# A two-layer decoder trunk on one core: bias rows spread in two transfers, a store moved ahead of a weight group, the indexer a unit later

## The chip, the cores and the metric

One core of a Trainium2 chip runs the whole kernel. The metric is the device time of one execution in microseconds (us); lower is better. TensorE is the matrix engine, VectorE, ScalarE and GpSimd work on rows of 128 partitions, and SyncE here does nothing but issue DMAs. In the views the engines are PE (PEld: its weight loads), DVE, ACT, POOL and SP.

## The reference, cut to what matters

Input 512 tokens x 1024, two layers, four kinds of attention side by side (A, B, C, D; four heads each), all in float32.

```python
u = rms_norm(h, norm_pre[layer]); proj = u @ w_in[layer]        # 512x1024 @ 1024x4136
# C: the indexer chooses 128 keys for each query
logit = einsum('bqhd,bsd->bqhs', q_idx, k_idx) * 32 ** -0.5      # 8 heads of 32
score = einsum('bqhs,bqh->bqs', relu(logit), w_idx) * 8 ** -0.5
score = where(keys <= t, score, NEG_INF)                         # the mask
_, idx = lax.top_k(score, 128)
# D: two softmax maps of width-32 heads, bias by distance, a = p[0] - lam * p[1]
# B: three dilated windows merged; A: latent attention; each branch is gated by SiLU
y = concat(A, B, C, D) @ w_out[layer]; h = h + rms_norm(y, norm_post[layer])
```

One table of position biases (32 buckets, 12 head columns) serves both layers. B, C and D read it by the distance of query and key.

## The kernel before

**Units.** The combined projection is cut into 16 weight groups (`GROUPS`, lines 48 to 65) of 256 columns or fewer, and four groups of `w_out`. A group is computed in units: a feature unit is 128 columns by 512 tokens (`bank<-uT,w`), a token unit (groups cv, dv, bv) 128 tokens by 256 columns. A unit is 24 matmuls, since each float32 operand is split in a high and a low part of a narrower type and three products are added (`three`, line 1217). Units write one of two work banks in turn (line 1185), and a work bank must have been read before the next but one unit.

**Weight groups.** Three slots hold them. SyncE loads group g + 3 once group g was used up (`load_group`, line 549). ScalarE makes the high part of a loaded group (line 737), GpSimd the low part in four pieces (line 697), and TensorE waits for it ahead of the group's first unit (line 1257). Behind which step of the order the conversion of a group stands on ScalarE and GpSimd is worked out by `convert_steps` (line 333): it counts a cost over the steps that follow the freeing of the slot (2 for a feature unit, 1 for a token unit, 1 for aup and pv) and stops at `CONVERT_AFTER`, 4 unless a group is named. On ScalarE it stands directly behind its step's own work.

**The order.** Every engine walks the same list `SEQUENCE` and does its share of each step, in order. `layer_steps` (line 120) builds one layer's list from tables. Around the change it is, in both layers:

```
unit cq 0, cq 1, qi 0, qi 1, dq 0, idx 0, dq 1, idx 1, dv 0, idx 2, dv 1, idx 3, dv 2, idx 4, dv 3, idx 5,
dk 0, idx 6, idx 7, topk 4 rounds, dk 1, topk 3 rounds, gd 0, scores 0 (maps 0, 1), topk 2 rounds, gd 1,
scores 0 (maps 2 to 4), gb 0, scores 0 (5, 6), topk 1, ...
```

**The indexer.** The groups qi, dq and dk go by another way than the rest: ScalarE copies the unit's high part to `staging` (line 822), VectorE writes the low part beside it (line 1033), SyncE stores both to `parts_dram` (line 637) and reloads them in three pieces, stacked over 96 partitions, as `qidx` or `dqk` (line 626; `STACK_AT` gives the step of each reload). A reload waits for its store, so SyncE stands there. Step idx h (line 1271): TensorE computes head h's logits for three query blocks in the three score banks (line 1283), ScalarE applies relu (line 832), and VectorE adds each, times its weight, to `select`, both inputs in SBUF (line 1046); head 0 adds the mask. Head 0 waits for the reload of qi 0, head 4 for that of qi 1 (line 1280). Then come 48 top-k rounds on VectorE (MAX8 and MATCH_REPLACE8, lines 967 and 968), spread over later steps; the first waits for all the sums.

**Scores.** Step scores j a b does maps a to b - 1 of head-job j (D's heads first, eight maps each). TensorE writes one of three score banks (line 1302 for D), and may write the fourth map only after VectorE has read the first (`score_bank`, line 1194; `shifted`), which adds the bias strip and takes the maximum (line 1074). The first scores of D wait for the reloads of dq 0 and dk 0 (line 1289).

**Bias rows.** TensorE makes a 13 x 640 table (12 heads and the mask), VectorE copies it out, and at unit cq 1 SyncE stores it to DRAM, waits, spreads it to 13 strips of 128 x 512 in one DRAM to DRAM transfer, waits for that, and loads the mask (lines 601 to 610). Only then does it load the next group and go on to the store of qi 0. Strips of D are loaded at idx 0, the others at later norms. All DMAs go through SyncE's one queue.

Of the kernel before, what the change touches and what calls it, by code (L numbers as in the profile page):

```python
# [21 lines left out]
P = 128  # L22
DEPTH, SEQ, DM = 2, 512, 1024
NB = SEQ // P
KC = DM // P
HD = 64
HEADS = 4
# [7 lines left out]
TABLE_W = SEQ + P  # L35
# [4 lines left out]
for _n, _w in (("cq", 192), ("ckv", 128), ("kr", 32), ("ga", 256), ("bq", 256), ("bk", 256), ("bv", 256),  # L40
# [27 lines left out]
NG = NGI + NGO  # L68
GO_W = DM // NGO
GW = 264  # L70
GI = {g[0]: i for i, g in enumerate(GROUPS)}
WIDTH = [sum(w for _, w in g[1]) for g in GROUPS] + [GO_W] * NGO
SLOTS = 3
# [3 lines left out]
TOPK_ROUNDS = 3 * TOPK // 8  # L77
BRANCHES = "DBCA"
JOBS = [(b, h) for b in BRANCHES for h in range(HEADS)]
NJ = len(JOBS)  # L80
# [24 lines left out]
]  # L105


TOPK_START = (4, 3)
TOPK_SLOT = [(2, 0, 0, 1, 0), (0, 1, 1, 1, 1), (0, 0, 2, 1, 0), (3, 0, 2, 0, 0), (1, 0, 0, 2, 2), (1, 1, 3, 0, 2),
             (2, 1, 5, 3, 1)]  # L110

NORM_FIRST = (5, 16,)
SCORES_FIRST = (1, 2, 14, 15, 16, 17,)
TURN_LATE = (7, 9,)
MIX_AT = {9: (6,), 11: (7,), 13: (3, 2), 14: (4,), 15: (5,), 17: (0,)}
FILL_AT = (7, 7, 7, 8)
SQUARES_AT, AUP_HEAD_AT = 8, 9


def layer_steps():  # L120

    feat = lambda g: [("unit", g, 0), ("unit", g, 1)]
    idx = lambda a, b: [("idx", h) for h in range(a, b)]
    rounds = [0]

    def topk(n):
        a = rounds[0]
        rounds[0] = min(a + n, TOPK_ROUNDS)
        return [("topk", a, rounds[0])] if rounds[0] > a else []


    st = HEAD_UNITS + feat("cq") + feat("qi")
    st += [("unit", "dq", 0)] + idx(0, 1) + [("unit", "dq", 1)] + idx(1, 2) + [("unit", "dv", 0)]
    st += idx(2, 3) + [("unit", "dv", 1)] + idx(3, 4) + [("unit", "dv", 2)] + idx(4, 5)
    st += [("unit", "dv", 3)] + idx(5, 6) + [("unit", "dk", 0)] + idx(6, 7) + idx(7, 8)
    st += topk(TOPK_START[0]) + [("unit", "dk", 1)] + topk(TOPK_START[1]) + [("unit", "gd", 0)]
    extra = {0: [("unit", "gd", 1), ("unit", "gb", 0)], 1: [("unit", "gb", 1), ("unit", "ckv", 0)],
             2: [("unit", "bq", 0), ("unit", "bq", 1)], 3: [("unit", "bk", 0), ("unit", "bk", 1)],
             4: [("unit", "cqq", 0)], 5: [("unit", "cqq", 1), ("unit", "ck", 0), ("unit", "ck", 1)],
             6: [("unit", "bv", 0), ("unit", "bv", 1), ("unit", "bv", 2), ("unit", "bv", 3), ("unit", "gc", 0)],  # L150
             7: [("unit", "gc", 1)], 8: [("unit", "ga", 0)], 9: [("unit", "ga", 1)],
             10: [("aup", 0), ("aup", 1), ("aturn", 0)],
             11: [("aup", 2), ("aturn", 1), ("aup", 3), ("aturn", 2), ("aturn", 3)]}
    late = []
    for j in range(NJ + 2):
        n = MAPS[j] * NB if j < NJ else 0
        ex = extra.get(j, [])
        r = TOPK_SLOT[j] if j < len(TOPK_SLOT) else (TOPK_ROUNDS, 0, 0, 0, 0)
        half = (len(ex) + 1) // 2
        cut = (0, 2, 5, 7, 8) if n > NB else (0, 2, 4) if ex else (0, 2, 4)  # L160
        part = [[("scores", j, a, b)] if n else [] for a, b in zip(cut, cut[1:])] + [[], []]
        norm = [("norm", j - 1)] if 0 < j <= NJ else []
        turns = [("turn", j - 1, kb) for kb in range(NB)] if norm else []

        if j == 7:
            st += topk(TOPK_ROUNDS)
        st += [("fill", 8 + i) for i, slot in enumerate(FILL_AT) if slot == j]
        st += norm + part[0] if j in NORM_FIRST else part[0] + norm
        st += late
        late = []  # L170

        if j >= NJ:
            st += [("ya", j - NJ)]
        if not ex:
            st += part[1]
        if j - 3 in (1, 3):
            st += [("dscale", (j - 3) // 2)]
        st += topk(r[0])
        for e in ex[:half]:
            st += [e] + topk(r[1])  # L180
        if j - 3 >= HEADS and j % 2:
            st += [("pv", PV_OF[j - 3])]
        if ex:
            st += part[1] + turns[:2] if j in SCORES_FIRST else turns[:2] + part[1]
        if j - 3 in (1, 3):
            st += [("dnorm", (j - 3) // 2)]
        st += topk(r[2])
        for e in ex[half:]:
            st += [e] + topk(r[1])
        st += part[2]  # L190
        st += [("mix", k) for k in MIX_AT.get(j, ())]
        if 2 <= j < 2 + HEADS:
            st += [("pv", j - 2)]
        st += topk(r[3])
        if j == NJ:
            st += turns[:2] + [("ya", 2)] + turns[2:]
        else:
            rest = turns[2:] if ex else turns
            if j in TURN_LATE:
                rest, late = rest[:-2], rest[-2:]  # L200
            st += rest
        st += part[3]
        if j - 2 in (1, 3):
            st += [("dsquares", (j - 2) // 2)]
        st += topk(r[4])
        st += {SQUARES_AT: [("squares_a",)], AUP_HEAD_AT: [("aup_head",)]}.get(j, [])
    st += [("mix", 1)]
    assert rounds[0] == TOPK_ROUNDS
    return st


# [115 lines left out]


LOW_KS = 2
CONVERT_AFTER = {3: 3, 5: 5}  # L330


def convert_steps():
# [17 lines left out]
def trunk(nc, x, w_in, w_out, norm_pre, norm_post, mla_q_norm, mla_kv_norm, mla_w_uq, mla_w_ukv,  # L351
# [7 lines left out]
    with ExitStack() as ctx:  # L359
# [171 lines left out]
        def jobs_scored(l, j):  # L531

            return l * NSJ + S_AT[j + 1]
# [14 lines left out]
        def _(sp):  # L548
# [45 lines left out]
            load_group(2)  # L594
            STRIP_ROW = {"B": 0, "C": 4, "D": 8}

            def load_strip(dst, row):
                return sp.dma_start(dst, strips_dram[row])

            for l, step in SEQUENCE:  # L600
                if (l, step) == (0, ("unit", "cq", 1)):

                    sp.wait_ge(table_copied, 1)
                    sp.dma_start(table_dram, table[:]).then_inc(table_stored, 16)
                    sp.wait_ge(table_stored, 16)
                    shifts = bass.AP(tensor=table_dram.tensor, offset=table_dram.offset + P - 1,
                                     ap=[[TABLE_W, 13], [-1, P], [1, SEQ]])
                    sp.dma_start(strips_dram, shifts).then_inc(strips_stored, 16)
                    sp.wait_ge(strips_stored, 16)
                    load_strip(mask[:], 12).then_inc(mask_loaded, 16)  # L610
                if step in STACK_AT:


                    s = STACK_AT[step]
                    name, c = STACKED[s]
                    if s == 0 and l > 0:
                        sp.wait_ge(h_stored, 16 * NB * l)
                    if c == 1 and name != "qi":

                        sp.wait_ge(scores_ready, l * NS + NS_IDX // (2 if name == "dq" else 1))  # L620
                    sp.wait_ge(parts_stored[s % 2], 16 * (3 * l + s // 2 + 1))
                    for r, part in enumerate((0, 1, 0) if name == "dk" else (0, 0, 1)):
                        rows = slice(DQK * r, DQK * (r + 1))
                        dst = qidx[rows, 4 * c:4 * c + 4, :] if name == "qi" else dqk[c][rows, int(name == "dk"), :, :]
                        src = parts_dram[s % 2, :, part, :].rearrange("(m p) t -> p m t", p=DQK)
                        sp.dma_start(dst.bitcast(F32), src).then_inc(stack_loaded[s], 16)
                g = group_ended_by(step)
                if g is not None:
                    load_group(l * NG + g + SLOTS)
                if step[0] == "unit" and step[1:] in STACKED:  # L630

                    s = STACKED.index(step[1:])
                    wait_unit_emptied(sp, l * NU + UNIT_AT[step])
                    before = 6 * l + s - 2
                    if before >= 0:
                        sp.wait_ge(stack_loaded[before % 6], 16 * STACK_DMAS * (before // 6 + 1))
                    sp.dma_start(parts_dram[s % 2], staging[:, s % 2].bitcast(F32)).then_inc(parts_stored[s % 2], 16)
                if step == ("idx", 0):
                    for h in range(HEADS):
                        if l > 0:  # L640
                            sp.wait_ge(shifted, jobs_scored(l - 1, 8 + h))
                        load_strip(strips[:, h, :], STRIP_ROW["D"] + h).then_inc(strips_loaded[h], 16)
                if step[0] == "norm" and JOBS[step[1]][0] in "DB":

                    j = step[1]
                    h = JOBS[j][1]
                    sp.wait_ge(shifted, jobs_scored(l, j))
                    load_strip(strips[:, h, :], STRIP_ROW[BRANCHES[j // HEADS + 1]] + h
                               ).then_inc(strips_loaded[h], 16)
                if step == ("norm", 3):  # L650
# [821 lines left out]
```

## Time and profile before

| what | value |
|---|---|
| median of 2 runs | 733.65 us (733.58 to 733.71) |
| profiled execution | 732.52 us |
| its span, first to last instruction | 730.6 us |
| mean granted TensorE clock | 0.97 |
| busy: TensorE, weight load, VectorE, ScalarE, GpSimd | 92%, 75%, 59%, 45%, 33% |

The busy shares are of the span. The weight loads overlap the matmuls. The granted clock is a share of 2.4 GHz; 0.50 is the 1.2 GHz level. Times in the rows below count from the span's start.

### The profile page before, as it was taken

The numbers are of one execution on the slowest core, as the hardware profiler recorded it, in microseconds if no ns is written. First come the engines' busy times: TensorE is split into PE (matmuls) and PEld (weight loads), VectorE is DVE, ScalarE is ACT, GpSimd is POOL, SyncE is SP. The second block draws the span as 40 slices with busy tenths as digits, with TensorE's granted clock in tenths as the row PEclk, the third lists the DMA queues.
The fourth block names the chain that finished last, engine by engine and source line by source line (L and its number), as shares of the span: only waits on it lengthen the run. The fifth ranks groups of instructions, "written<-read, shape, count | busy, mean of one in ns | idle before, by whom it ended". The sixth has DMA issues, their size and how long they took to land. (4 is left out here: it accounts for less than half of the span.)

```text
span 730.6 us, 10470 instructions
## 1 busy us (share of the span) xinstructions
PE 674.4 (92%) x3836; PEld 544.9 (75%) x3836; DVE 432.1 (59%) x1067; ACT 329.8 (45%) x750; POOL 241.6 (33%) x208
## 2 busy tenths in 40 slices
PE   3996999999999999789998999999999999988996
PEld 2884977787888764458997888778788876444896
DVE  4211497889789655551182148887988975556114
ACT  4422453565333636751434344456434354665121
POOL 1343334253236632000535344425323564200030
PEclk9998999999999989989999999999999998998999
DMA  8367975423222210303353487743322221030202
GB/s 267 82 238 230 254 195 143 135 82 104 73 73 73 73 57 1 116 0 116 88 154 108 123 259 229 196 116 101 102 73 73 73 74 58 0 116 1 80 26 98
DMA packets 66754, 81.48 MB, mean 112 GB/s; under 512 B 10720, under 2 KB 52320, under 8 KB 66703
## 3 DMA queue, kind: packets, MB, share of 16 engines
q1 hardware_dynamic: 66703, 80.81, 36.3%
q8 instruction: 31, 0.51, 0.3%
q14 instruction: 20, 0.16, 0.1%
HBM read 70.28 MB, written 13.93 MB: 115 GB/s over the span
## 5 line engine op out<-in xcount | busy, mean ns | idle before, releaser
L697 POOL TENSOR_TENSOR w_low<-w_raw,w_high 128x512 fp32r<-128x512 f32 (+2 forms) x156 | 198.9, 1307 | 396.1 <-ACT w_high L737 396.1
L1219 PE MATMUL bank<-uT,w_high 128*128 128x512 f32 x400 | 160.8, 402 | 0.0
L1221 PE MATMUL bank<-uT,w_low 128*128 128x512 f32 x400 | 159.2, 398 | 0.0
L1220 PE MATMUL bank<-uT,w_high 128*128 128x512 f32 x400 | 159.1, 398 | 0.0
L841 ACT ACTIVATE probs<-probs,negmax 128x128 f32<-128x128 f32 (+3 forms) x160 | 89.0, 558 | 92.8 <-DVE negmax L1074 92.5
L1219 PEld LDWEIGHTS bank<-uT,w_high 128*128 128x128 f32 x400 | 76.2, 190 | 18.4 <-issue 1.0
L1221 PEld LDWEIGHTS bank<-uT,w_low 128*128 128x128 f32 x400 | 76.0, 190 | 18.0
L1220 PEld LDWEIGHTS bank<-uT,w_high 128*128 128x128 f32 x400 | 76.0, 190 | 16.5
L737 ACT ACTIVATE w_high<-w_raw 128x2048 fp32r<-128x2048 f32 (+2 forms) x40 | 74.7, 1867 | 29.1 <-DMA w_raw<-in_w_out 23.8
L1219 PE MATMUL bank<-w_high,mix 128*128 128x256 f32 x256 | 72.4, 283 | 1.0 <-DVE mix L1159 1.0
L1221 PE MATMUL bank<-w_high,mix 128*128 128x256 f32 x256 | 71.6, 280 | 0.0
L1220 PE MATMUL bank<-w_low,mix 128*128 128x256 f32 x256 | 71.6, 280 | 0.0
L1325 PE MATMUL bank<-ident,probs 128*128 128x128 f32 x320 | 49.8, 285 | 13.2 <-ACT turned L854 8.9
L1219 PE MATMUL bank<-w_high,uT 128*128 128x256 f32 (+1 forms) x192 | 56.4, 294 | 6.0 <-issue 4.3
L1325 PEld LDWEIGHTS bank<-ident,probs 128*128 128x128 f32 x320 | 36.4, 144 | 27.1 <-ACT turned L854 11.9
L854 ACT ACTIVATE turned<-bank 128x512 f32<-128x512 f32 (+3 forms) x128 | 48.4, 430 | 18.0 <-PE bank L1325 17.1
L1220 PE MATMUL bank<-w_low,uT 128*128 128x256 f32 (+1 forms) x192 | 55.1, 287 | 0.0
L1221 PE MATMUL bank<-w_high,uT 128*128 128x256 f32 (+1 forms) x192 | 55.0, 287 | 0.0
L967 DVE MAX8 best<-select 128x8 f32<-128x512 f32 (+2 forms) x96 | 53.6, 558 | 1.9
L968 DVE MATCH_REPLACE8 select<-best,select 128x512 f32<-128x512 f32 (+2 forms) x96 | 52.1, 543 | 0.0
L1219 PEld LDWEIGHTS bank<-w_high,mix 128*128 128x128 f32 x256 | 48.2, 188 | 1.8 <-DVE mix L1159 1.4
L1074 DVE CUSTOM_DVE_ANT_0 probs<-bank,strips 128x128 f32<-128x128 f32 (+1 forms) x104 | 45.1, 471 | 6.6 <-PE bank L1221 5.4
(145 smaller groups left out, 1081.5 us busy)
## 6 DMA issues: line engine op xcount, KB each, us to landing
w_raw<-in_w_in SPq DMA_DIRECT2D x28, 1024.0 KB, 5.5
w_raw<-in_w_out SPq DMA_DIRECT2D x8, 1024.0 KB, 5.0
parts_dram<-staging SPq DMA_DIRECT2D x12, 512.0 KB, 5.9
strips<-strips_dram SPq DMA_DIRECT2D x24, 256.0 KB, 4.9
dqk<-parts_dram SPq DMA_DIRECT2D x24, 256.0 KB, 4.5
hX<-in_x SPq DMA_DIRECT2D x8, 512.0 KB, 5.9
strips_dram<-table_dram SPq DMA_DIRECT2D x1, 3328.0 KB
qidx<-parts_dram SPq DMA_DIRECT2D x12, 256.0 KB, 4.5
```

Of the source, the lines that this page charges most:

```text
L697: ins = nc.gpsimd.tensor_tensor(w_low[:, s, ks, 0:w], w_raw[:, s, ks, 0:w], w_high[:, s, ks, 0:w].bitcast(F32), ALU.subtract)
L737: nc.scalar.activation(w_high[:, g % SLOTS, :, 0:w], w_raw[:, g % SLOTS, :, 0:w], ACT.Copy).then_inc(w_high_done, 1)
L841: nc.scalar.activation(pr, pr, ACT.Exp, bias=negmax[:, j % 4, m, q:q + 1], scale=-1.0, accum_out=sums[:, j % 4, m, q:q + 1]).then_inc(exp_ ...
L854: nc.scalar.activation(turned[j % 2][:, TOFF[kb]:TOFF[kb] + w], bank[:, TURN + t % 2, 0:w], ACT.Copy).then_inc(turn_emptied, 1)
L967: after(nc.vector.max(best[:], row))
L968: after(nc.vector.match_replace(row, best[:], row, MARK))
L1074: nc.vector.tensor_tensor_reduce(sl, bank[:, SCORE + n % 3, 0:WID[q]], bias, -1.0, 3.0e38, ALU.add, ALU.min, negmax[:, j % 4, m, q:q + 1]) ...
L1219: nc.tensor.matmul(out_ap, lh, rh, start=start, stop=False)
L1220: nc.tensor.matmul(out_ap, lh, rl, start=False, stop=False)
L1221: return nc.tensor.matmul(out_ap, ll, rh, start=False, stop=stop)
L1325: ins = nc.tensor.transpose(bank[:, TURN + t % 2, (q - kb) * P:(q - kb + 1) * P], buf[:, POFF[q] + kb * P:POFF[q] + (kb + 1) * P], ident[:])
```

## The change

It writes a layer's order out as text. Against the order that the tables gave, it differs in one stretch, in both layers:

```
unit cq 0, cq 1, qi 0, qi 1, dq 0, dq 1, idx 0, dv 0, idx 1, dv 1, idx 2, dv 2, idx 3, dv 3, idx 4, dk 0,
idx 5, idx 6, dk 1, idx 7, topk 4 rounds, gd 0, topk 3 rounds, scores 0 (maps 0, 1), ...
```

From there on it is step for step the same. `CONVERT_AFTER` gets 6 for group 4 (dv): its conversion stands behind dq 0 instead of qi 1; all others stay where they were, group 5 behind dv 0, group 7 behind dk 1. In layer 0 the rows are spread in two transfers, 8 to 12 (D and the mask) at cq 1 without a wait behind it, 0 to 7 at idx 4; the mask is loaded at qi 1, and the first wait for the second transfer stands at norm 0. In both layers the load of group 4 moves from cq 1 to behind the store of qi 0.

```diff
@@ -105,107 +105,42 @@
-TOPK_START = (4, 3)
...
+SCHEDULE = """
+    unit cq 0, unit cq 1, unit qi 0, unit qi 1, unit dq 0, unit dq 1, idx 0, unit dv 0, idx 1, unit dv 1, idx 2
+    unit dv 2, idx 3, unit dv 3, idx 4, unit dk 0, idx 5, idx 6, unit dk 1, idx 7, topk 4, unit gd 0, topk 3
+    scores 0 0 2, topk 2, unit gd 1, scores 0 2 5, unit gb 0, scores 0 5 7, topk 1, scores 0 7 8
...
+"""
 
 
 def layer_steps():
...
-    st = HEAD_UNITS + feat("cq") + feat("qi")
-    st += [("unit", "dq", 0)] + idx(0, 1) + [("unit", "dq", 1)] + idx(1, 2) + [("unit", "dv", 0)]
-    st += idx(2, 3) + [("unit", "dv", 1)] + idx(3, 4) + [("unit", "dv", 2)] + idx(4, 5)
-    st += [("unit", "dv", 3)] + idx(5, 6) + [("unit", "dk", 0)] + idx(6, 7) + idx(7, 8)
-    st += topk(TOPK_START[0]) + [("unit", "dk", 1)] + topk(TOPK_START[1]) + [("unit", "gd", 0)]
...
+    st = list(HEAD_UNITS)
+    rounds = 0
+    for words in SCHEDULE.replace("\n", ",").split(","):
+        words = words.split()
+        if not words:
+            continue
+        step = tuple(int(w) if w.isdigit() else w for w in words)
+        if step[0] == "topk":
+            step = ("topk", rounds, rounds + step[1])
+            rounds = step[2]
+        st.append(step)
+    assert rounds == TOPK_ROUNDS
     return st
@@ -327,7 +262,7 @@
 
 
 LOW_KS = 2
-CONVERT_AFTER = {3: 3, 5: 5}
+CONVERT_AFTER = {3: 3, 4: 6, 5: 5}
 
 
 def convert_steps():
@@ -594,6 +529,12 @@
             load_group(2)
             STRIP_ROW = {"B": 0, "C": 4, "D": 8}
 
+            def spread_rows(a, b):
+
+                shifts = bass.AP(tensor=table_dram.tensor, offset=table_dram.offset + a * TABLE_W + P - 1,
+                                 ap=[[TABLE_W, b - a], [-1, P], [1, SEQ]])
+                sp.dma_start(strips_dram[a:b], shifts).then_inc(strips_stored, 16)
+
             def load_strip(dst, row):
                 return sp.dma_start(dst, strips_dram[row])
 
@@ -603,11 +544,13 @@
                     sp.wait_ge(table_copied, 1)
                     sp.dma_start(table_dram, table[:]).then_inc(table_stored, 16)
                     sp.wait_ge(table_stored, 16)
-                    shifts = bass.AP(tensor=table_dram.tensor, offset=table_dram.offset + P - 1,
-                                     ap=[[TABLE_W, 13], [-1, P], [1, SEQ]])
-                    sp.dma_start(strips_dram, shifts).then_inc(strips_stored, 16)
+                    spread_rows(STRIP_ROW["D"], 13)
+                if (l, step) == (0, ("unit", "qi", 1)):
+
                     sp.wait_ge(strips_stored, 16)
                     load_strip(mask[:], 12).then_inc(mask_loaded, 16)
+                if (l, step) == (0, ("idx", 4)):
+                    spread_rows(0, STRIP_ROW["D"])
                 if step in STACK_AT:
 
 
@@ -625,7 +568,7 @@
                         src = parts_dram[s % 2, :, part, :].rearrange("(m p) t -> p m t", p=DQK)
                         sp.dma_start(dst.bitcast(F32), src).then_inc(stack_loaded[s], 16)
                 g = group_ended_by(step)
-                if g is not None:
+                if g is not None and step != ("unit", "cq", 1):
                     load_group(l * NG + g + SLOTS)
                 if step[0] == "unit" and step[1:] in STACKED:
 
@@ -635,6 +578,8 @@
                     if before >= 0:
                         sp.wait_ge(stack_loaded[before % 6], 16 * STACK_DMAS * (before // 6 + 1))
                     sp.dma_start(parts_dram[s % 2], staging[:, s % 2].bitcast(F32)).then_inc(parts_stored[s % 2], 16)
+                if step == ("unit", "qi", 0):
+                    load_group(l * NG + GI["cq"] + SLOTS)
                 if step == ("idx", 0):
                     for h in range(HEADS):
                         if l > 0:
@@ -645,6 +590,8 @@
                     j = step[1]
                     h = JOBS[j][1]
                     sp.wait_ge(shifted, jobs_scored(l, j))
+                    if l == 0 and j == 0:
+                        sp.wait_ge(strips_stored, 32)
                     load_strip(strips[:, h, :], STRIP_ROW[BRANCHES[j // HEADS + 1]] + h
                                ).then_inc(strips_loaded[h], 16)
                 if step == ("norm", 3):
```

## Rows read from the trace of the kernel before

**Rows 1.** The page's engine table: busy time, share of the span, instructions.
```profile
PE 674.4 (92%) x3836; PEld 544.9 (75%) x3836; DVE 432.1 (59%) x1067; ACT 329.8 (45%) x750; POOL 241.6 (33%) x208
```

**Rows 2.** TensorE's waits: engine, line, what it waited for: us in total, times, longest.
```profile
PE bank L1283 <- DMA qidx<-parts_dram: 6.9, 1, 6.9
...
PE bank L1302 <- DVE negmax L1074: 2.6, 3, 1.2
```

**Rows 3.** Timeline, TensorE, layer 0: start us, us, instruction, [idle before <- releaser].
```profile
70.61 1.30 PE L1283 MATMUL bank<-kidx,qidx 96*128 96x512 f32 x3 [6.93 <-DMA qidx<-parts_dram]
```

**Rows 4.** Timeline, SyncE's queue, layer 0.
```profile
39.91 0.93 SPq L608 DMA_DIRECT2D strips_dram<-table_dram  x1
56.01 0.36 SPq L598 DMA_DIRECT2D mask<-strips_dram  x1
...
56.88 0.58 SPq L637 DMA_DIRECT2D parts_dram<-staging  x1
63.70 1.28 SPq L626 DMA_DIRECT2D qidx<-parts_dram  x3
```

**Rows 5.** Windows, layer 0: length, PE, PEld, DVE, ACT, POOL busy, PEclk, DMA share, GB/s.
```profile
63.70:66.40 2.70, 0.00 (x0) 0.00 (x0) 0.69 (x1) 1.18 (x2) 1.93 (x2) 0.99 0.48 133
66.40:76.60 10.20, 5.99 (x15) 4.86 (x16) 1.68 (x3) 1.25 (x3) 3.00 (x3) 0.50 0.78 226
79.54:82.91 3.37, 3.37 (x29) 3.32 (x27) 2.27 (x4) 1.75 (x4) 0.00 (x0) 1.00 1.02 392
```

**Rows 6.** Timeline, VectorE, layer 0.
```profile
53.24 0.69 DVE L1033 SCALAR_TENSOR_TENSOR staging<-bank,staging 128x512 fp32r<-128x512 f32 x1 [3.66 <-ACT staging L822]
```

**Rows 7.** Timeline, SyncE's queue, layer 1.
```profile
413.43 0.34 SPq L637 DMA_DIRECT2D parts_dram<-staging  x1
416.10 1.28 SPq L626 DMA_DIRECT2D qidx<-parts_dram  x3
417.62 0.39 SPq L558 DMA_DIRECT2D w_raw<-in_w_in  x1
418.98 0.34 SPq L637 DMA_DIRECT2D parts_dram<-staging  x1
426.61 1.26 SPq L626 DMA_DIRECT2D qidx<-parts_dram  x3
```

**Rows 8.** Timeline, ScalarE, layer 1.
```profile
423.25 0.60 ACT L822 ACTIVATE staging<-bank 128x512 fp32r<-128x512 f32 x1 [3.22 <-PE bank L1221]
...
429.46 0.60 ACT L822 ACTIVATE staging<-bank 128x512 fp32r<-128x512 f32 x1 [4.47 <-PE bank L1221]
...
456.86 0.60 ACT L822 ACTIVATE staging<-bank 128x512 fp32r<-128x512 f32 x1 [3.90 <-PE bank L1221]
457.35 1.91 ACT L737 ACTIVATE w_high<-w_raw 128x2048 fp32r<-128x2048 f32 x1
462.35 0.60 ACT L815 ACTIVATE gate<-bank 128x512 f32<-128x512 f32 x1 [3.09 <-PE bank L1221]
...
468.16 0.60 ACT L815 ACTIVATE gate<-bank 128x512 f32<-128x512 f32 x1 [0.52 <-PE bank L1221]
```

**Rows 9.** Timeline, GpSimd, layer 1.
```profile
420.11 5.06 POOL L697 TENSOR_TENSOR w_low<-w_raw,w_high 128x512 fp32r<-128x512 f32 x4 [4.85 <-ACT w_high L737]
...
445.42 5.98 POOL L697 TENSOR_TENSOR w_low<-w_raw,w_high 128x512 fp32r<-128x512 f32 x4 [4.37 <-ACT w_high L737]
```

**Rows 10.** Timeline, VectorE, layer 1.
```profile
430.70 1.67 DVE L1046 SCALAR_TENSOR_TENSOR select<-probs,wi,select 128x512 f32<-128x512 f32 x3
...
445.86 4.40 DVE L1046 SCALAR_TENSOR_TENSOR select<-probs,wi,select 128x512 f32<-128x512 f32 x3 [1.75 <-ACT probs L832]
...
450.78 3.68 DVE L1046 SCALAR_TENSOR_TENSOR select<-probs,wi,select 128x512 f32<-128x512 f32 x6
...
460.57 0.69 DVE L1033 SCALAR_TENSOR_TENSOR staging<-bank,staging 128x512 fp32r<-128x512 f32 x1
...
466.32 0.28 DVE L1074 CUSTOM_DVE_ANT_0 probs<-bank,strips 128x128 f32<-128x128 f32 x1
```

More of the change, by code:

```diff
@@ L105 @@
 ]
-TOPK_START = (4, 3)
[L109 to L117, printed above, removed]
-def layer_steps():
[L132 to L139, printed above, removed]
-    st = HEAD_UNITS + feat("cq") + feat("qi")
-    st += [("unit", "dq", 0)] + idx(0, 1) + [("unit", "dq", 1)] + idx(1, 2) + [("unit", "dv", 0)]
-    st += idx(2, 3) + [("unit", "dv", 1)] + idx(3, 4) + [("unit", "dv", 2)] + idx(4, 5)
-    st += [("unit", "dv", 3)] + idx(5, 6) + [("unit", "dk", 0)] + idx(6, 7) + idx(7, 8)
-    st += topk(TOPK_START[0]) + [("unit", "dk", 1)] + topk(TOPK_START[1]) + [("unit", "gd", 0)]
[L147 to L208, printed above, removed]
@@ new lines @@
+SCHEDULE = """
+    unit cq 0, unit cq 1, unit qi 0, unit qi 1, unit dq 0, unit dq 1, idx 0, unit dv 0, idx 1, unit dv 1, idx 2
+    unit dv 2, idx 3, unit dv 3, idx 4, unit dk 0, idx 5, idx 6, unit dk 1, idx 7, topk 4, unit gd 0, topk 3
+    scores 0 0 2, topk 2, unit gd 1, scores 0 2 5, unit gb 0, scores 0 5 7, topk 1, scores 0 7 8
+    scores 1 0 2, norm 0, unit gb 1, topk 1, scores 1 2 5, turn 0 0, turn 0 1, topk 1, unit ckv 0, topk 1, scores 1 5 7, topk 1, turn 0 2, turn 0 3, scores 1 7 8, topk 1
+    scores 2 0 2, norm 1, unit bq 0, scores 2 2 5, turn 1 0, turn 1 1, topk 2, unit bq 1, scores 2 5 7, pv 0, topk 1, turn 1 2, turn 1 3, scores 2 7 8
+    scores 3 0 2, norm 2, topk 3, unit bk 0, turn 2 0, turn 2 1, scores 3 2 5, topk 2, unit bk 1, scores 3 5 7, pv 1, turn 2 2, turn 2 3, scores 3 7 8, dsquares 0
+    scores 4 0 2, norm 3, dscale 0, topk 1, unit cqq 0, turn 3 0, turn 3 1, scores 4 2 4, dnorm 0, pv 2, topk 2, turn 3 2, turn 3 3, topk 2, norm 4
+    scores 5 0 2, topk 1, unit cqq 1, topk 1, unit ck 0, topk 1, turn 4 0, turn 4 1, scores 5 2 4, topk 3, unit ck 1, topk 1, pv 3, turn 4 2, turn 4 3, dsquares 1, topk 2
+    scores 6 0 2, norm 5, dscale 1, topk 2, unit bv 0, topk 1, unit bv 1, topk 1, unit bv 2, topk 1, turn 5 0, turn 5 1, scores 6 2 4, dnorm 1, topk 5, unit bv 3, topk 1, unit gc 0, turn 5 2, turn 5 3, fill 8, fill 9, fill 10
+    scores 7 0 2, norm 6, unit gc 1, pv 4, turn 6 0, turn 6 1, scores 7 2 4, fill 11
+    scores 8 0 2, norm 7, turn 6 2, turn 6 3, unit ga 0, turn 7 0, turn 7 1, scores 8 2 4, turn 7 2, turn 7 3, squares_a
+    scores 9 0 2, norm 8, unit ga 1, pv 5, turn 8 0, turn 8 1, scores 9 2 4, mix 6, aup_head
+    scores 10 0 2, norm 9, turn 8 2, turn 8 3, aup 0, aup 1, turn 9 0, turn 9 1, scores 10 2 4, aturn 0, turn 9 2, turn 9 3
+    scores 11 0 2, norm 10, aup 2, aturn 1, aup 3, pv 6, turn 10 0, turn 10 1, scores 11 2 4, aturn 2, aturn 3, mix 7, turn 10 2, turn 10 3
+    scores 12 0 2, norm 11, scores 12 2 4, turn 11 0, turn 11 1, turn 11 2, turn 11 3
+    scores 13 0 2, norm 12, scores 13 2 4, pv 7, mix 3, mix 2, turn 12 0, turn 12 1, turn 12 2, turn 12 3
+    scores 14 0 2, norm 13, scores 14 2 4, mix 4, turn 13 0, turn 13 1, turn 13 2, turn 13 3
+    scores 15 0 2, norm 14, scores 15 2 4, pv 8, mix 5, turn 14 0, turn 14 1, turn 14 2, turn 14 3, norm 15, ya 0, turn 15 0, turn 15 1, ya 2, turn 15 2, turn 15 3, ya 1, pv 9, mix 0, mix 1
```

## The prediction

> **What bounds the kernel now.** I read the page's engine table first, then TensorE's waits, then the timeline about the longest of them, then the clock in windows. The reader is to see that TensorE is busy 92% of the span [rows 1], so that a change pays or costs only what it takes from, or adds to, TensorE's idle and slow time. After the start-up the longest single idle stretch is one of 6.9 us, once, in layer 0: the indexer's head 0 waits for `qidx` [rows 2, 3]. SyncE's timeline names the chain behind it [rows 4]. SyncE issues the 13-row spread at 39.9, stands until 56.0 for it, and only then loads the mask, the weight group and stores the projection (56.88); that store lands at 63.7, its reload is issued there, and head 0 starts at 70.61. TensorE had nothing left at 70.61 - 6.93 = 63.7. The stall costs more than its length: the granted clock is 1.00 until 66.4 and 0.50 (the 1.2 GHz level) from 66.4 to 76.6, of which TensorE is busy 5.99 us [rows 5]. At 2.4 GHz that work takes half, so 3.0 us more are lost. The stall is worth 6.9 + 3.0 = 9.9 us.
>
> **Part 1: the SyncE queue and head 0 in layer 0.** The spread of D's four rows and the mask is 5 of 13 rows: 15.2 x 5/13 = 5.8 us after its issue (40.8), landed near 47, and SyncE doesn't stand for it. The projection's store waits only for VectorE's copy (53.24 + 0.69 = 53.9 [rows 6]) and leaves at 54.0, now ahead of group 4. With nothing in front it lands like its fellows in 3 to 6 us, at 57 to 60; the reload of three times 256 KB stands behind the 1 MiB weight group. From layer 1: 0.75 + 1 + 0.5 MiB issued from 416.10 on were through at 426.61 [rows 7], 4.7 us per MiB. So group 4, mask and reload (2 MiB) are through by 56.6 + 9.4 = 66 at the latest. Head 0 now comes one unit later, at 63.7 + 5.5 = 69.2. It is ready with 3 us to spare: the 9.9 us go.
>
> **Part 2: group 4's conversion, both layers.** It moves from behind unit qi 1 to behind dq 0 (the due cost 6 instead of 4). In layer 1, whose trace is clean: ScalarE copies dq 0 at 423.25 [rows 8], 0.5 later starts the conversion, 1.9 us as that at 457.35, so to 425.65; GpSimd's low half takes 5.06 [rows 9], to 430.8. TensorE wants dv 0 after dq 1 (5.5) and head 0 (0.7, from 429.46 - 423.25 = 6.2 for both), at 429.3. It waits 1.5 us, a wait that isn't there before. Its load is no later than that: issued behind qi 0's store (413.43 [rows 7]) near 414, it is through by 420. Per layer +1.5, so +3.0 in all; between 0 (GpSimd's hand-over earlier than I read) and 2.5 each.
>
> **Part 3: heads 0 to 7 a unit later, both layers.** The number of unit and head matmuls is the same; 0.7 us of waiting between two heads behind dk 0 stays, as heads 5 and 6 now stand there as 6 and 7 did. What changes is VectorE. Before, head 7's three sums end at 450.78 + 3.68 = 454.5, two us ahead of the end of dk 1, and the top-k rounds start at once [rows 10]. Now head 7 stands behind dk 1. On ScalarE two things of step dk 1 come ahead of its relu: the copy and group 7's conversion (1.91, at 457.35 [rows 8]; it is due at dk 1 in both kernels, but before had head 7 ahead of it). Count from ScalarE's copy of dk 1, T (456.86 before): copy 0.5, conversion 1.9, first relu 0.6 with 0.1 of hand-over, 3.1. The three sums then run beside GpSimd's low half of group 7. What that costs is seen at 445.86, where GpSimd was busy (445.42, 5.98 us): 4.40 us for three, against 1.67 for the three at 430.70 with GpSimd idle [rows 9, 10]. Sums to 7.5. Four rounds take 460.57 - 454.46 = 6.1: 13.6. The gate of gd 0, 0.6: 14.2. Three rounds, 466.32 - 460.57 less 0.6 each for the copy of dk 1 and the gate around them, 4.55: 18.75. The first score map 0.28: T + 19.0.
> TensorE can't start the fourth score map (scores 0, map 3) before that, since it needs the bank of the first. It gets there at T + 0.7 (head 7) + 5.5 (gd 0) + 5.8 (two maps, gd 1; 468.16 - 462.35) + 0.1 = T + 12.1. Before, the map was done at 466.6 = T + 9.7 and wanted at T + 11.4: 1.7 us of slack, which hid everything that the rounds cost. Now it is a stall of 6.9 us in each layer. Queued behind it on TensorE are gb 0 and all the rest of the layer, so nothing returns it: 2 x 6.9 = +13.8. VectorE itself then has two more rounds and waits for gb 0 again, as it does before, so the lateness doesn't grow. Bounds of the stall: 4.2 if GpSimd doesn't slow the sums (1.67), 8 if each sum waits for a whole GpSimd piece, a quarter of 5.06 [rows 9]: 3 x 1.27 + 1.67 = 5.5 us, or of 5.98, 6.2.
> The Trainium skill (SBUF — State Buffer, Who interferes with whom) says that a VectorE instruction with two SBUF inputs and a GpSimd one that reads SBUF contend for shared ports, and that the loser waits for the whole of the other's instruction. By that the sums come nearer to 5.5 than to 4.4, the two stalls to 8 us each, and the time to 749; the measured row has 4.40.
>
> **Part 4: the second spread in layer 0.** Eight rows enter the queue at idx 4, ahead of dk 0's store, whose reload scores 0 needs. The queue is one behind the other, so I add up what it holds from 54.0. Store, group 4, mask, reload, group 5, qi 1's store: 4 MiB at up to 4.7 us, through at 70 to 73. Reload and dq 0's store, 1.25 MiB: 76 to 79. Reload, group 6, dq 1's store, 2.25 MiB: 86.5 to 89. There SyncE gets on, issues a reload, group 7 and, near 89, the spread; with the strips (1 MiB, at the 392 GB/s of 79.54 to 82.91 [rows 5] 2.7 us) they are through up to group 7 at 97 to 100. A lone store lands in 2.7 (413.43 to 416.10 [rows 7]), so some 2 of the 15.2 us are no throughput: 1.0 a row, 8.1 for eight, to 105 to 108. Then store and reload, 2.7 + 4: 112 to 115. TensorE wants scores 0 at 104.3 (dk 1 is done near 98.1, and 0.7 + 5.5 follow); the stall of part 3 would begin only after gd 1 and lets scores 0 come as late as 111.3. The two overlap, and in layer 0 the larger counts. I take 112, whose working is nearest to an undisturbed queue: 7.5 in place of 6.9, +0.6 (0 to +4). Should the top-k chain not be late, this wait stays.
>
> **Part 5: the clock.** Each new stall is as long as the old one (6.9 us), after which TensorE worked 6.0 us at half clock. I take 2.7 per layer, +5.4 (bounds 0 and 6.5).
>
> **Sum.** -9.9 + 3.0 + 13.8 + 0.6 + 5.4 = +12.9 against the profiled execution, 732.5 (span 730.6 and 1.9 around it): 745.4. The median of the runs shown, 733.65, is 1.1 above it, so 746.5; I say 746.
>
> **Rivals.**
> A, faster (on the other side): the top-k chain isn't late. For it: the first stall is real and goes. Against: [rows 8, 10]. Place: the first map of scores 0; it decides if T + 19.0 is really below T + 12.1, that is if over 6.9 us of sums and rounds fall away. Then layer 1 has only +1.5, layer 0 -9.9 + 1.5: -6.9, 726.7; with part 4's wait (7.5 and 2.7 of clock) 737.
> B: the stalls come, the clock stays at 2.4 GHz. For it: TensorE's other waits, at most 1.2 for VectorE's maps [rows 2], are short. Against: [rows 5]. 746.5 - 5.4 = 741.
> C: the queue of part 4 goes at 4.7 us per MiB throughout (scores 0 at 115, +3) and the sums wait for whole pieces (+1.1 in layer 1, hidden in layer 0), with both stalls at half clock to the end of the bounds (+1): 751.
>
> **How the numbers follow.** Forecast 0.62, A 0.10 (half of it with part 4's wait), B 0.16, C 0.12. Range: B's end less a gap in the stall, 738, up to 752; below lies A's better half, above some of C. Faster by over 2% (under 719) 0.01; 2% is about what a measurement of this kernel can tell from no change. Slower by over 2% starts at 748.3: C and the upper tail of the forecast, 0.24. Within 2%: 0.75.
>
> **What would show it.** Right: no wait for `qidx` at head 0; a wait of 1.5 us for `w_low` (or issue) at dv 0, twice; in layer 1 one of some 7 us of TensorE for VectorE's `negmax` at line 1302's matmuls (of `dqk` into a bank), the first MAX8 about 10 us later behind the start of dk 1 than before, three sums taking 4.4; in layer 0 a wait of 7 us for `dqk`, and a granted clock of 0.50 after both. Wrong: first MAX8 within 3 us of dk 1's copy, or a span under 730.

## The result and the profile after

The changed kernel takes 746.76 us (median of 11 runs, 743.27 to 751.91), the kernel before 733.08 in the 10 runs beside it. The ratio is 1.021, with an interval of 1.018 to 1.025: slower, and whether by more than 2% can't be told. (Ratios, here and below, leave out the executions that lie over 1.5% above the fastest of their kernel, so they aren't the quotient of the two medians.) The profiled execution took 746.49, before it was 732.52; its span is 744.7 against 730.6.

TensorE's waits, after: in total, times, longest.

```profile
PE bank L1161 <- DVE u L881: 11.8, 3, 8.1
PE bank L1249 <- DVE negmax L1021: 9.7, 5, 6.9
PE bank L1249 <- issue: 8.9, 1, 8.9
...
PE bank L1166 <- POOL w_low L644: 3.1, 2, 1.6
```

The wait for `qidx` of [rows 2] is gone. Three take its place: 6.9 us for VectorE, which has to read the first score map, 8.9 ahead of the first D map (put down to "issue", since no engine ended it), and two of 1.55 for GpSimd's `w_low`. TensorE's timeline has them at these instructions (start, length, instruction, idle before it).

```profile
70.64 0.38 PE L1166 MATMUL bank<-w_high,uT 128*128 128x256 f32 x1 [1.55 <-POOL w_low L644]
...
112.82 0.77 PE L1249 MATMUL bank<-dqk 96*128 96x128 f32 x2 [8.92 <-issue]
...
433.01 0.38 PE L1166 MATMUL bank<-w_high,uT 128*128 128x256 f32 x1 [1.56 <-POOL w_low L644]
...
479.17 0.90 PE L1249 MATMUL bank<-dqk 96*128 96x512 f32 x2 [6.92 <-DVE negmax L1021]
```

The chain behind the last one is seen on ScalarE and VectorE in layer 1, and answers to [rows 8, 10]. First ScalarE's timeline, then VectorE's.

```profile
460.24 0.60 ACT L769 ACTIVATE staging<-bank 128x512 fp32r<-128x512 f32 x1 [4.21 <-PE bank L1168]
460.74 1.91 ACT L684 ACTIVATE w_high<-w_raw 128x2048 fp32r<-128x2048 f32 x1
462.55 1.24 ACT L779 ACTIVATE probs<-bank 128x512 f32<-128x512 f32 x3
466.30 0.60 ACT L762 ACTIVATE gate<-bank 128x512 f32<-128x512 f32 x1 [2.52 <-PE bank L1168]
```

```profile
463.17 4.40 DVE L993 SCALAR_TENSOR_TENSOR select<-probs,wi,select 128x512 f32<-128x512 f32 x3 [1.60 <-ACT probs L779]
467.60 0.69 DVE L914 MAX8 best<-select 128x8 f32<-128x512 f32 x1
...
478.82 0.29 DVE L1021 CUSTOM_DVE_ANT_0 probs<-bank,strips 128x128 f32<-128x128 f32 x1
```

ScalarE copies dk 1 at 460.24, converts group 7, and only then does head 7's relu, at 462.55. VectorE's three sums start at 463.17 and take 4.40 us with GpSimd at work from 462.72; the run with group 7's conversion moved shows below that they take 1.67 without it. The first top-k round starts 7.4 us behind the copy of dk 1; before, it ran 2.4 us ahead of that copy. VectorE gets to the first map at 478.82, 18.6 us behind the start of the copy. GpSimd's timeline, to set beside [rows 9]:

```profile
462.72 6.00 POOL L644 TENSOR_TENSOR w_low<-w_raw,w_high 128x512 fp32r<-128x512 f32 x4 [8.25 <-ACT w_high L684]
```

Layer 0's other wait is read from SyncE's queue.

```profile
53.29 0.35 SPq L580 DMA_DIRECT2D parts_dram<-staging  x1
...
56.43 1.42 SPq L569 DMA_DIRECT2D qidx<-parts_dram  x3
...
88.20 0.72 SPq L536 DMA_DIRECT2D strips_dram<-table_dram  x1
92.51 4.14 SPq L580 DMA_DIRECT2D parts_dram<-staging  x1
107.30 1.26 SPq L569 DMA_DIRECT2D dqk<-parts_dram  x3
```

The store of qi 0 now lands in 3.1 us and its reload is out at 56.43, where [rows 4] had 63.70. But the store of dk 0, put into the queue at 92.51 behind the eight-row spread of 88.20, is through only at 107.30, 14.8 us later, and its reload lets TensorE on at 112.8.

### The profile page after: what moved, and what is told of

It reads as the page before. It is cut to its first block and busy times, and to the rows that moved or that the text cites. A ratio compares the mean times of both kernels' runs of the same rounds, so it can differ in the third digit from the quotient of the medians.

```text
span 744.7 us, 10470 instructions
## 1 busy us (share of the span) xinstructions
PE 676.8 (91%) x3836; PEld 546.9 (73%) x3836; DVE 437.6 (59%) x1067; ACT 329.6 (44%) x750; POOL 243.4 (33%) x208
## 5 line engine op out<-in xcount | busy, mean ns | idle before, releaser
L993 DVE SCALAR_TENSOR_TENSOR select<-probs,wi,select 128x512 f32<-128x512 f32 (+2 forms) x42 | 42.1, 1065 | 15.9 <-ACT probs L779 15.9
```

Source lines behind the costliest of these rows:

```text
L993: nc.vector.scalar_tensor_tensor(row, probs[relus[0] % 4][:, 0:WID[q]], wi[:, q, h:h + 1], before, ALU.mult, ALU.add).then_inc(index_added, 1)
```

## The experiments

Ten variants of the kernel were measured. Beside each time I give the span times the mean granted clock, as a rough time with the clock's scatter taken out: it is 717 to 721 in the runs of the changed kernel and 707 to 711 in those of the one before, while the time itself wanders by 8 us and more. It counts an idle stretch at half clock by half, so it is a guide and no sum. The kernel before took 733.1 beside the changed kernel and 730.4 to 732.1 beside the ten, so a difference of two times that weren't measured side by side is good to 2 or 3 us only. Where the granted clock is 0.50, half of TensorE's busy time is counted as lost, as in the prediction.

**The old order of the heads, all else as changed**

```diff
-unit dq 1, idx 0, unit dv 0, idx 1, ... unit dk 0, idx 5, idx 6, unit dk 1, idx 7, topk 4, unit gd 0, topk 3
+idx 0, unit dq 1, idx 1, unit dv 0, ... unit dk 0, idx 6, idx 7, topk 4, unit dk 1, topk 3, unit gd 0
```

> Mine: the late top-k chain goes in both layers, layer 1 loses its 6.9 us wait at scores 0 with 3.0 of half clock, and the waits at dv 0 fall from 1.5 to about 0.6. In layer 0 the wait of scores 0 for dqk stays (7 to 9 us), and head 0, a unit earlier again, waits some 2 us for qidx. So some 10 us under the changed kernel, 735 to 738. Rival (the transfers and the queue order cost the time, the order of the heads little): within 3 us of the changed kernel, and layer 1 no faster.

Measured: 735.6 (729.3 to 741.5), ratio to before 1.006 (1.003 to 1.009); span times clock 712. TensorE's waits:

```profile
PE bank L1249 <- issue: 6.1, 1, 6.1
...
PE bank L1230 <- DMA qidx<-parts_dram: 3.4, 2, 2.1
PE bank L1249 <- DVE negmax L1021: 2.6, 3, 1.2
```

As expected: the long wait for the maps is gone in both layers (the longest is 1.2, as before), 2.1 us for `qidx` return in layer 0, the waits at dv 0 are down to 0.5 (layer 1) and none, and 6.1 for the reload of dk 0 stays. Its store is still behind the spread (92.68, through at 103.37), so that wait doesn't hang on the top-k chain. The 1.3 for `qidx` in layer 1 I hadn't expected. The moved load of group 4 stands ahead of the reload there too; the layer-0 run below, which has this order of heads and moves the load in layer 0 alone, has no such wait in layer 1.

**Head 7 ahead of dk 1**

```diff
-idx 5, idx 6, unit dk 1, idx 7, topk 4
+idx 5, idx 6, idx 7, unit dk 1, topk 4
```

> Head 7 ahead of dk 1, all else as changed. Mine: the rounds start some 8 us earlier, and layer 1's wait of TensorE for the maps goes with its half clock (-9.9); three heads in a row cost TensorE 1 to 2 us for score banks in each layer; layer 0 keeps its wait for dqk. 738 to 741. Rival (the rounds themselves are the load, wherever head 7 stands): layer 1 keeps a wait of over 4 us, time 744 or more.

Measured: 741.2 (739.6 to 744.7), ratio 1.014 (1.008 to 1.021); span times clock 717.

TensorE's timeline, heads 5 to 7 in layer 0 and the fourth map in layer 1:

```profile
90.12 1.04 PE L1230 MATMUL bank<-kidx,qidx 96*128 96x512 f32 x3 [0.71 <-ACT probs L779]
...
92.29 0.50 PE L1230 MATMUL bank<-kidx,qidx 96*128 96x512 f32 x1 [1.13 <-ACT probs L779]
93.86 1.00 PE L1230 MATMUL bank<-kidx,qidx 96*128 96x384 f32 x2 [1.07 <-ACT probs L779]
...
475.96 0.67 PE L1249 MATMUL bank<-dqk 96*128 96x512 f32 x2 [1.37 <-DVE negmax L1021]
```

Layer 1's wait for the fourth map falls from 6.9 to 1.4 us; the price is heads in a row, 0.7 + 1.1 + 1.1 in layer 0 (0.7 + 0.4 in layer 1), and in both layers 3.4 us of busy TensorE at half clock behind them (94.13 to 97.55, 455.94 to 459.36), 1.7 lost each. So where head 7 stands makes the wait, not the number of rounds. I had expected no wait at all; 1.4 is left. In layer 0 the first map still waits for `dqk`, 5.5 us, and comes at 112.80, as in the changed kernel (112.82): the queue sets that time.

**Group 7's conversion behind head 7**

```diff
 CONVERT_AT = convert_steps()
+CONVERT_AT[("unit", "dk", 1)].remove(7)
+CONVERT_AT[("topk", 0, 4)] = [7]
```

> Group 7's conversion behind head 7 instead of ahead of it. Mine: the chain from dk 1's copy to the first map loses the conversion (1.9) and the slowing of the sums by GpSimd (2.7), so 19 us become 14.4, layer 1's wait 6.9 becomes 2.3 and its half clock goes; layer 0 doesn't move, since there the wait for dqk is the longer. 738 to 741. Rival (GpSimd doesn't slow the sums, only the conversion's 1.9 counts): the wait is 5 us, three sums still take 4.4, time 743 or more.

Measured: 742.9 (739.0 to 744.1), ratio 1.015 (1.009 to 1.021); span times clock 716. The timelines of ScalarE, VectorE and TensorE in layer 1:

```profile
457.83 0.60 ACT L771 ACTIVATE staging<-bank 128x512 fp32r<-128x512 f32 x1 [4.22 <-PE bank L1170]
458.32 1.25 ACT L781 ACTIVATE probs<-bank 128x512 f32<-128x512 f32 x3
459.43 1.94 ACT L686 ACTIVATE w_high<-w_raw 128x2048 fp32r<-128x2048 f32 x1
```

```profile
459.06 1.67 DVE L995 SCALAR_TENSOR_TENSOR select<-probs,wi,select 128x512 f32<-128x512 f32 x3
460.77 0.69 DVE L916 MAX8 best<-select 128x8 f32<-128x512 f32 x1
```

```profile
472.35 0.67 PE L1251 MATMUL bank<-dqk 96*128 96x512 f32 x2 [2.52 <-DVE negmax L1023]
```

The relu comes right behind the copy, GpSimd starts only at 461.45, the three sums take 1.67, and the wait is 2.5 us. The sums start 1.2 us behind the copy instead of 2.9, which is the conversion's 1.7, and take 2.7 less; together that is the 6.9 - 2.5 = 4.4 by which the wait is shorter, so both terms hold, and the rival that GpSimd doesn't slow the sums falls. Behind the 2.5 us the clock stays at 1.00. Layer 0's wait ahead of the first map stays, at 8.0 for 8.9. The profiled run is in the expected range; the median is 2 above it.

**Group 4's conversion at qi 1 again**

```diff
-CONVERT_AFTER = {3: 3, 4: 6, 5: 5}
+CONVERT_AFTER = {3: 3, 5: 5}
```

> Group 4's conversion back behind qi 1. Mine: the two waits of 1.5 us for w_low at dv 0 go; what follows them in layer 0 gives part back, because scores 0 waits for dqk at a time set by the queue, and layer 1's waits stay: -1.5 to -3.0, 743.5 to 745. Rival (the load of group 4 now comes too late for this place): ScalarE waits for w_raw and the copy of dq 0 comes late, no gain.

Measured: 743.8 (740.9 to 746.2), ratio 1.017 (1.009 to 1.024); span times clock 718. No wait for `w_low` from GpSimd is left, so these two came from the conversion's place. Layer 0 gives its share back, as expected: the wait ahead of the first map is 9.3 instead of 8.9. In layer 1 the maps wait 6.0 and 0.7. The time fell by the 3 us that were expected, but that is within what two sets of runs differ by, and the intervals overlap.

**The second spread at gd 1**

```diff
-                if (l, step) == (0, ("idx", 4)):
+                if (l, step) == (0, ("unit", "gd", 1)):
                     spread_rows(0, STRIP_ROW["D"])
```

> The changed kernel with the second spread at unit gd 1 instead of idx 4. Mine: layer 0's wait of 8.9 us for dqk goes, but TensorE only runs on to the fourth map, which waits for VectorE's top-k chain as in layer 1, some 7 us; so the two hide one another and the time falls by 0 to 3 us only. Rival (the spread is the cost of layer 0): the time falls by 9 to 11 us.

Measured: 746.5 (746.2 to 748.7), ratio 1.023 (1.019 to 1.027); span times clock 720. TensorE's waits, and its timeline at the fourth map in layer 0:

```profile
PE bank L1249 <- DVE negmax L1021: 16.3, 4, 6.9
```

```profile
117.32 0.90 PE L1249 MATMUL bank<-dqk 96*128 96x512 f32 x2 [6.91 <-DVE negmax L1021]
```

SyncE's queue in layer 0 shows that it was the spread: the store of dk 0, now with none ahead of it, is through in 4.4 us instead of 14.8.

```profile
92.98 0.34 SPq L580 DMA_DIRECT2D parts_dram<-staging  x1
97.33 1.27 SPq L569 DMA_DIRECT2D dqk<-parts_dram  x3
```

The 8.9 us are gone, and in their place layer 0 has the same 6.9 us for the fourth map as layer 1. The time doesn't move. The two mechanisms cover one another.

**Both: the spread at gd 1 and group 7 behind head 7** (the two edits above)

> The second spread late and group 7's conversion behind head 7, both. Mine: in layer 0 and in layer 1 the wait is then some 2.5 us, without half clock; layer 0 gives back 8.9 - 2.5 + 1.9 = 8.3, layer 1 7.4 as with the conversion alone: 729 to 732. Rival (they don't overlap, each is worth its own size): the sum of the two alone, so much less than that.

Measured: 736.9 (733.2 to 738.1), ratio 1.008 (1.005 to 1.010); span times clock 713. Layer 0 and layer 1 each wait 2.5 us for the map. The waits are as expected, and the 10 us under the changed kernel are more than the two alone gave (0 and 4), so the two don't add up but lay each other's gain free. But the time is 5 above the expectation. I had counted half clock as gone with the long waits, and it isn't: windows of the profiled run, about the fourth maps of layers 0 and 1, which start at 112.81 and 465.78 (columns as in [rows 5]).

```profile
113.60:117.01 3.41, 3.41 (x9) 2.64 (x8) 3.27 (x8) 1.61 (x4) 1.73 (x3) 0.50 0.83 266
465.17:472.00 6.83, 6.22 (x15) 5.01 (x16) 5.66 (x18) 4.20 (x12) 2.80 (x4) 0.50 0.39 134
```

They lose 1.7 and 3.1 us, together as much as the changed kernel's two (1.8 and 3.0, below), and about the 5 that are missing. The mean clock of these runs is 0.965 to 0.974, mostly 0.970, against 0.959 to 0.971 in the changed kernel.

**The old order, with the transfers of layer 0 alone**

```diff
-unit dq 1, idx 0, unit dv 0, idx 1, ... idx 5, idx 6, unit dk 1, idx 7, topk 4, unit gd 0, topk 3
+idx 0, unit dq 1, idx 1, unit dv 0, ... idx 6, idx 7, topk 4, unit dk 1, topk 3, unit gd 0
-CONVERT_AFTER = {3: 3, 4: 6, 5: 5}
+CONVERT_AFTER = {3: 3, 5: 5}
-                if (l, step) == (0, ("idx", 4)):
+                if (l, step) == (0, ("unit", "gd", 1)):
-                if g is not None and step != ("unit", "cq", 1):
+                if g is not None and (l, step) != (0, ("unit", "cq", 1)):
-                if step == ("unit", "qi", 0):
+                if (l, step) == (0, ("unit", "qi", 0)):
```

> The kernel before with the transfers of the change in layer 0 alone: the order of before, group 4's conversion at qi 1, its load moved in layer 0 only, the first spread without a wait, the second at gd 1. Mine: head 0 waits 2 us for qidx instead of 6.9 and there is no half clock behind it, nothing new elsewhere: 7 to 8 us faster than the kernel before, 725 to 726 where that takes 733. Rival (the second spread or the mask collides with something later): no faster than 730.

Measured: 726.0 (722.1 to 735.0, 10 runs), ratio to before 0.993 (0.990 to 0.996); span times clock 706, against 708 for the kernel before. TensorE's timeline at head 0, then a window behind it:

```profile
65.90 0.76 PE L1230 MATMUL bank<-kidx,qidx 96*128 96x512 f32 x3 [1.97 <-DMA qidx<-parts_dram]
```

```profile
66.78:70.19 3.41, 3.41 (x10) 2.64 (x9) 2.28 (x3) 0.88 (x3) 1.16 (x1) 0.50 0.54 206
```

Head 0 waits 2.0 us instead of 6.9, and the time is below both kernels'. The time is where it was expected, but the kernel before took 730.4 beside it, not 733, so that the gain is 4 to 5 us and not the 7 to 8 expected. That there would be no half clock behind the shorter wait was wrong: the window has 3.41 us of work at 0.50, 1.7 lost where the kernel before lost 3.0. The wait gave its 5 us, and the clock little on top.

**The changed kernel with TensorE kept busy in the long waits**

```diff
                 if kind == "scores":
...
+                    if (l, j, step[2]) in ((0, 0, 0), (1, 0, 2)):
...
+                        for i in range(24):
+                            nc.tensor.matmul(bank[:, PV, :], uT[:, 0, i % KC, 0:P], uT[:, 0, i % KC, :],
+                                             start=True, stop=True)
```

The 24 matmuls write pv's bank at a time when nothing reads it; in layer 0 they stand ahead of the first map, in layer 1 behind the third. It computes more than the reference asks.

> The changed kernel with 24 matmuls more in each of the two long waits (5.6 us of work, into the unused bank of pv), so that TensorE isn't idle there. Mine: the granted clock stays at 1.00 behind both, so it gives back 1.9 in layer 0 and 3.0 in layer 1 although it does more work: 741 to 743. Rival (the half clock has another cause than TensorE's idle time, or costs nothing): no faster, or slower.

Measured: 741.8 (741.1 to 744.2), ratio 1.017 (1.013 to 1.022); span times clock 724, clock 0.976 to 0.978 against 0.959 to 0.971. TensorE's timeline at the first map of layer 0 and the fourth of layer 1:

```profile
111.78 0.66 PE L1258 MATMUL bank<-dqk 96*128 96x128 f32 x2 [2.95 <-issue]
...
479.44 0.67 PE L1258 MATMUL bank<-dqk 96*128 96x512 f32 x2 [1.28 <-DVE negmax L1021]
```

A window of layer 0, from this first map on, and one of layer 1, about the fourth:

```profile
111.89:115.31 3.42, 3.42 (x10) 2.75 (x11) 3.25 (x9) 0.00 (x0) 0.00 (x0) 0.50 0.63 226
479.40:489.40 10.00, 8.59 (x37) 6.62 (x38) 8.06 (x24) 6.03 (x17) 2.83 (x4) 1.00 0.01 3
```

TensorE does 5.6 us more work in each layer and the kernel is faster: by 5 us in the medians, by 3 if each is set against the kernel before beside it. In layer 1 VectorE still gets to the first map 18.6 us behind the copy of dk 1 (479.09 and 460.53), so the chain's length didn't change; what changed is the clock behind it, which stays at 1.00 and gives the 3.0 us back. So there the half clock hangs on TensorE's idle stretch. In layer 0 the expectation failed: 2.95 us of idle time are left, and half clock still follows and costs 1.7, about what it cost in the changed kernel (1.8). Over the whole of the profiled runs TensorE does 40.2 us of its work at half clock in the changed kernel and 30.7 here, 4.7 us less lost: 3.0 in that place of layer 1, 0.1 in layer 0 and 1.6 in stretches that the edit doesn't touch.

**The order alone**: the kernel before with the heads a unit later; group 4's load and conversion and the one spread with its wait are as before (the edit is from the changed kernel).

```diff
-CONVERT_AFTER = {3: 3, 4: 6, 5: 5}
+CONVERT_AFTER = {3: 3, 5: 5}
...
-                    spread_rows(STRIP_ROW["D"], 13)
...
+                    sp.dma_start(strips_dram, shifts).then_inc(strips_stored, 16)
```

> The kernel before with the heads a unit later and nothing else (one spread with its wait, group 4 loaded and converted as before). Mine: layer 0's head 0 still waits for qidx, 1.4 us instead of 6.9, without half clock; no wait at dv 0 in layer 1; in both layers TensorE waits 6 to 7 us for the maps of scores 0, with 2 to 3 us of half clock behind it, and not for dqk in layer 0. -9.9 + 1.4 + 2 x 6.9 + 5 = +10: 741 to 745. Rival (the chain is late only together with the moved load and conversion): within 3 us of the kernel before, or faster.

Measured: 753.4 (752.2 to 754.8), ratio 1.030 (1.026 to 1.034); span times clock 718, clock 0.954 to 0.958. TensorE's waits:

```profile
PE bank L1243 <- DVE negmax L1015: 16.2, 5, 6.9
...
PE bank L1224 <- ACT probs L773: 4.1, 5, 1.3
```

The long waits are the expected ones: 6.9 and 6.7 us for the fourth map (16.2 with the small ones), none for `dqk`. So the order by itself makes the late chain in both layers. Head 0 doesn't wait for `qidx` as I had expected; 1.3 us stand ahead of head 1, for ScalarE's relu of head 0, which is late because ScalarE's copy of dq 1 stood 8.7 us for a store out of `staging`. But the time is 8 us over the expected range and even over the whole change. At span times clock the two are level, 718 and 719. The difference is half clock. In the profiled runs TensorE does 59.3 us of its work at half clock here and 40.2 in the changed kernel, 9.6 us more lost. 3.0 of it begin at head 6 of layer 0, behind heads 5 and 6, which wait three times for score banks (2.1 us in all, 0.7 in the changed kernel); 5.1 come after 600 us, in steps that neither kernel has changed. One window of that part, first the order alone, then the changed kernel (columns as in [rows 5]; the order alone is some us later in its steps by then, so the two hold not quite the same ones):

```profile
640.00:695.00 55.00, 47.02 (x203) 25.11 (x203) 27.93 (x92) 33.12 (x89) 4.94 (x4) 0.86 0.11 39
```

```profile
640.00:695.00 55.00, 46.66 (x255) 29.18 (x255) 28.75 (x97) 35.80 (x96) 4.94 (x4) 0.97 0.11 39
```

TensorE is busy for about as long in both, 47.0 and 46.7 of 55 us, at a mean clock of 0.86 and 0.97. Why the half clock falls there in one kernel and not in the other stays open.

**The order alone, TensorE kept busy in the two waits** (24 matmuls each, as above, behind the third map in both layers)

> The order alone (its time was 753.4, its granted clock 0.954 to 0.958 in every run), with a third map and 24 matmuls more in each of the two waits for the maps. Span times mean clock was 717.8 without them. Mine: what made the order alone slower than the whole change is half clock, begun by its idle stretches; with TensorE busy in the two long ones the clock goes to 0.965 or more and the time to 740 to 748, although there is more work. Rival (the order alone costs more by waits that I don't see): span times clock stays, clock stays, time 750 or more.

Measured: 745.8 (739.2 to 750.0), ratio 1.022 (1.015 to 1.028); span times clock 719 to 723, clock 0.964 to 0.979. As expected, more work and 8 us less time (6 by the ratios), while span times clock didn't fall: all of it is clock. In the profiled run, the fastest of the four, TensorE waits 1.5 and 1.1 us for the fourth map and the clock stays at 1.00 behind both; 27.3 us of its work are at half clock instead of 59.3. The two stretches behind the waits were 4.7 us of the loss, so most of what came back did so elsewhere. Why this kernel's clock is spread over 0.015 from run to run, and the order alone's over 0.004, stays open.

## Why the prediction was right

**The first stall (part 1).** Right. The store left at 53.3 and landed in 3.1; head 0 didn't wait. The old-order run, where head 0 comes a unit earlier, shows how much was to spare: there it waits 2.1, so a unit of 5.5 later it has some 3 us to spare. The 3.0 of half clock are gone too: the granted clock of the changed kernel is 1.00 up to 106.3. One figure of the working doesn't hold by itself: the 56.6 from which the reload is counted, "at the latest", is ahead of the 57 to 60 that the same sentences give for the store's landing. The store was in fact through by 56.43, so nothing hung on it.

**Group 4's conversion (part 2).** Right: 1.55 in layer 0, 1.56 in layer 1, for 1.5 foretold; they go when the conversion goes back.

**The late top-k chain (part 3).** Right in place and size: 6.92 for 6.9 in layer 1, three sums in 4.40, the first map begun at T + 18.6 for a computed T + 18.75. The bound of 5.5 for the sums, a whole GpSimd piece for each, didn't come; as in [rows 10] it was 4.40. The 749 that goes with this bound adds 1.1 us in both layers, though part 4 had put 7.5 for layer 0 already; by the prediction's own terms it is 748. The run with group 7's conversion moved split the chain into the terms that the sum had.

**The second spread (part 4).** The mechanism was right, and that it and the top-k chain hide one another in layer 0 too: taking the spread away alone gave nothing. The size was short: scores 0 were wanted at 103.9 and came at 112.8, 8.9 for 7.5. (The working's own 104.3 and 112 give 7.7.) The arrival was 0.8 later than counted and TensorE was there 0.4 earlier. TensorE then went through gd 1 partly at half clock, and the fourth map was ready when it came.

**The clock (part 5).** Right in place, near in size: 4.8 us behind the two new waits for 5.4. Windows of the changed kernel, first in layer 0, then in layer 1:

```profile
106.30:116.50 10.20, 3.68 (x10) 3.04 (x11) 9.75 (x21) 0.00 (x0) 0.00 (x0) 0.50 0.67 183
...
474.90:485.20 10.30, 6.03 (x15) 4.82 (x16) 9.15 (x26) 4.01 (x11) 2.81 (x4) 0.50 0.18 65
```

The clock fell to 0.50 in both waits and stayed there for some 10 us, as in [rows 5]. In layer 1 TensorE was busy for 6.03 us of it, so 3.0 were lost. In layer 0 the wait was longer and took up more of it: 3.68 busy, 1.8 lost. Over the whole span TensorE does 35.3 us of its work at half clock before and 40.2 after, 2.4 us more lost, as much as the sum has (5.4 less the 3.0 of the old stall); the rest of the half clock, 14.6 us lost before and 15.2 after, moved little in these two executions. That is partly luck: the prediction had no term for it, and the runs of the changed kernel alone spread over 8.6 us with the clock. Rival B (741, no half clock) has about the time of the run with the filled waits, 741.8, but that run isn't B's case: half clock stayed in layer 0 and 1.6 us of the gain came from elsewhere. Rival C's queue did cost more than I took, but not its full price.

**The sum.** -9.9 + 3.0 + 13.8 + 0.6 + 5.4 was +12.9; the profiled execution rose by 14.0 and the median by 13.7. Put together from the two profiled executions: -6.9 + 3.1 + 6.9 + 8.9 of waits and 2.4 of half clock are +14.4, for a span longer by 14.1. With a spread of 8.6 us among the runs, a forecast within 1 us of the median is closer than the method is good for. Rival A, on the other side, needed a chain that isn't late; the runs that made it so (the old order, and both late edits) are 10 and 11 us faster than the change, but none that keeps the heads a unit later beat the kernel before.

## What to carry to other kernels

Removing the longest wait of the bounding engine is worth its length only if the edit that removes it leaves the other engines' start times alone. Here a head was put a unit later on every engine, and on VectorE it carried the serial top-k rounds with it, whose slack was 1.7 us: before moving a step, write down for each engine what starts when the step ends, and how much slack that has. Where two new waits fall one behind the other, undoing one shows nothing, and that is no proof that it costs nothing.

## What the runs showed of the hardware

The scatter of this kernel's time from run to run is mostly TensorE's clock. The changed kernel ran in 743.3 us at a mean clock of 0.971 and in 751.9 at 0.959, with spans of 741.4 and 750.0: times clock, 719.9 and 719.3. In every kernel whose trace is shown here, the waits of 5.5 us and more at head 0 and at the score maps had a stretch at the 1.2 GHz level at their end or behind them, and where matmuls whose results nothing reads were put into waits of 6.9 us (layer 1 with the change, both layers with the order alone), it was gone. Short waits in the same places went both ways: behind 2.0 us (layer 0 alone), 2.5 twice (both late edits) and 2.95 (filled, layer 0) the level fell, behind 2.1 (old order) and 2.5 (group 7 late) it didn't. So a wait cut to 2 or 3 us can't be counted on to give its half clock back, and what decides it these runs don't show.
